# Attention stage of a two-layer hybrid block: sparse-branch operands made on GpSimd, and one product in place of two for the compressed branch

## The diff under test

The query columns are scaled when they are projected. The high and low halves of the sparse queries and keys and the gates' last step, which ScalarE and VectorE made, are made by GpSimd, in an order sorted by item number: the values after item 14's back, the keys at item 19, queries 0 to 2 at item 27, the gates at 30, query tile 3 at 34, tiles 4 to 7 at 38, 43, 45 and 55. The second load of queries moves, in the sync engine's queue, from behind the compression to between `w1` pieces 2 and 3; as before it waits for `q_low` 4, the low halves of four query tiles. For the compressed branch the low half of the exponentials is put in rows 64 to 127 of the tile that has the high half in rows 0 to 63, the values are doubled over the partitions, and one product with 128 rows takes the place of two with 64.

```diff
+                        scale = float(HD ** -0.5) if groups[g].parts[0][0] == COL["nq"] else 1.0
+                        act.activation(stage[...], acc[unit % 3][:]..., ACT.Copy, scale=scale).then_inc(s.taken, 1)
...
-        KEYS0 = first_item[4]
-        query_at = [first_item[6] - 2 + 2 * i if i < 4 else first_item[NL + NB * (i - 3)] for i in range(NT)]
+        VALUES, KEYS = at_item["back", 2] + 1, at_item["back", 3] + 1
+        GATES = at_item["back", 4] + 4
+        QUERIES = [at_item["back", 4] + 1] * 3 + [at_item["back", 5] + 1, OUT0 - 3, OUT0 + 2, OUT0 + 4, at_item["back", 10] + 1]
...
                     def load_queries(half):
                         if half:
                             sp.wait_ge(s.q_low, 4)
                         else:
-                            sp.wait_ge(s.k_high, 4)
                             sp.wait_ge(s.k_low, 2)
...
                     load_queries(0)
-                    for piece in range(2, PARTS):
+                    load_w1(2)
+                    load_queries(1)
+                    for piece in range(3, PARTS):
                         load_w1(piece)
                     sp.wait_ge(s.compressed, 1)
                     load_first_rows(sp, ahead, w)
-                    load_queries(1)
...
+                    def query_halves(i):
+                        here = raw_q[:, :, (i % 4) * P:(i % 4 + 1) * P]
+                        pool.wait_ge(s.q_loaded, 32 * (i // 4) + 32)
+                        pool.tensor_copy(q1[0:HD, :, tile_at(i)], here[0:HD]).then_inc(s.q_high, 1)
+                        pool.wait_ge(s.q_high, 2 * i + 1)
+                        pool.tensor_copy(q2[HD:P, :, tile_at(i)], here[HD:P]).then_inc(s.q_high, 1)
+                        pool.wait_ge(s.q_high, 2 * i + 2)
+                        pool.tensor_tensor(q1[HD:P, :, tile_at(i)], here[HD:P], q2[HD:P, :, tile_at(i)].bitcast(F32), ALU.subtract).then_inc(s.q_low, 1)
+                        pool.wait_ge(s.q_low, i + 1)
+                    def queries(i):
+                        query_rows(i)
+                        query_halves(i)
+                    def keys(b):
+                        pool.wait_ge(s.k_loaded, 32)
+                        pool.tensor_copy(k1[b][:], raw[:, b - 1, :]).then_inc(s.k_high, 1)
+                        pool.wait_ge(s.k_high, b)
+                        pool.tensor_tensor(k2[b][HD:P, :], raw[HD:P, b - 1, :], k1[b][HD:P, :].bitcast(F32), ALU.subtract).then_inc(s.k_low, 1)
...
+                    turns = [(at_item["back", g], finish, g) for g in range(len(groups))]
+                    turns += [(VALUES, values, 1), (VALUES, values, 2), (KEYS, keys, 1), (KEYS, keys, 2), (GATES, sigmoids, None), (OUT0, compressed_copies, None)]
+                    turns += [(QUERIES[i], queries, i) for i in range(NT)]
+                    finished = 0
+                    for _, make, n in sorted(turns, key=lambda turn: turn[0]):
+                        if make is not finish and finished:
+                            pool.wait_ge(s.written, finished)
+                        make(n)
+                        finished += make is finish
...
+                            if b == 0:
+                                mm = pe.matmul(out[:, g % 2, cols], value, eh[:, r, j * P:z * P], start=first, stop=last, skip_group_check=True)
+                                j = z
+                                continue
...
-                    def key_highs(b, half):        # ScalarE, four of 128x512 in a layer
-                    def query_highs(i):            # ScalarE, two of 64x512 for each tile
-                    def query_lows(i):             # VectorE, one of 64x512 for each tile
```

More of the change, by code:

```diff
@@ L1856, in take @@
                     elif by_features(g):
-                        act.activation(stage[:, t - 1:t + 1, :], acc[unit % 3][:].rearrange("p (a c) -> p a c", c=GW), ACT.Copy).then_inc(s.taken, 1)
+                        scale = float(HD ** -0.5) if groups[g].parts[0][0] == COL["nq"] else 1.0
+                        act.activation(stage[:, t - 1:t + 1, :], acc[unit % 3][:].rearrange("p (a c) -> p a c", c=GW), ACT.Copy, scale=scale).then_inc(s.taken, 1)
                     else:
@@ L2234, in attention @@
         identr, masks, mask_cmp = sbr("identr", [P, P]), sbr("masks", [P, 2, P]), sbr("mask_cmp", [P, NT, NK])
-        vm, v0 = sbr("vm", [P, NT, H, 2 * HD]), sbr("v0", [NK, 2 * HD])
+        vm, v0 = sbr("vm", [P, NT, H, 2 * HD]), sbr("v0", [P, 2 * HD])
         values_at = nc.sbuf_base
@@ L2349, in attention @@
         for i in range(NT):
-            assert last_unit[i] <= item_step[query_at[i]] < min(n for n, q in enumerate(units) if q.branch is not None and q.rows[0][1] == i)
+            assert last_unit[i] <= item_step[QUERIES[i]] < min(n for n, q in enumerate(units) if q.branch is not None and q.rows[0][1] == i)
         with ExitStack() as c1:
@@ L2405, in attention @@
                                        "mask_loaded", "small_loaded", "q_loaded", "u_ready", "compressed", "tanh_ready", "hid_ready", "cmp_ready",
-                                       "cmp_high", "cmp_low", "cmp_copied", "v0_high", "v0_low", "zeroed", "k_rows", "k_high", "k_low",
+                                       "cmp_high", "cmp_low", "cmp_copied", "v0_high", "v0_low", "v0_copied", "zeroed", "k_rows", "k_high", "k_low",
                                        "mask_copied", "v_high", "v_low", "gate_tanh", "gated", "gates_set", "q_zeroed", "q_rows", "q_high", "q_low"))
@@ new lines, in queries @@
+                    def queries(i):
[6 more added lines that the diff above has]
+                        pool.tensor_tensor(k2[b][HD:P, :], raw[HD:P, b - 1, :], k1[b][HD:P, :].bitcast(F32), ALU.subtract).then_inc(s.k_low, 1)
+                        pool.wait_ge(s.k_low, b)
@@ new lines, in sigmoids, with values @@
+                    def sigmoids(_):
+                        pool.wait_ge(s.gate_tanh, 1)
+                        pool.tensor_scalar(gates[:], gates[:], 0.5, 0.5, ALU.mult, ALU.add).then_inc(s.gated, 1)
+                        pool.wait_ge(s.gated, 1)
+                        pool.tensor_tensor(gates[:, :, :, 0], gates[:, :, :, 0], any_cmp[:].unsqueeze(2).to_broadcast([P, NT, H]),
+                                           ALU.mult).then_inc(s.gates_set, 1)
+                    def values(b):
+                        pool.wait_ge(s.t_loaded, 16)
+                        pool.wait_ge(s.k_turned, NT)
+                        here = raw_t[:, :, (b - 1) * HD:b * HD]
+                        pool.tensor_copy(v[b][:, :, 0:HD], here).then_inc(s.v_high, 1)
+                        pool.wait_ge(s.v_high, b)
+                        pool.tensor_tensor(v[b][:, :, HD:2 * HD], here, v[b][:, :, 0:HD].bitcast(F32), ALU.subtract).then_inc(s.v_low, 1)
@@ L2498, in finish, with compressed_copies @@
+                    def compressed_copies(_):
+                        pool.wait_ge(s.cmp_high, 1)
+                        pool.tensor_copy(k1[0][HD:P, 0:NCMP], k1[0][0:HD, 0:NCMP]).then_inc(s.cmp_copied, 1)
+                        pool.wait_ge(s.cmp_copied, 1)
+                        pool.wait_ge(s.v0_low, 1)
+                        pool.tensor_copy(v[0][HD:P, :], v[0][0:HD, :]).then_inc(s.v0_copied, 1)
+                        pool.wait_ge(s.v0_copied, 1)
                     def finish(g):
@@ L2545, in _ @@
                                                peT[:, i, g0 * 8:g0 * 8 + 8].unsqueeze(1).to_broadcast([P, NG, CMP_STRIDE // 2]), ALU.add).then_inc(s.u_ready, 1)
[L2546 to L2560, removed]
-                    pool.wait_ge(s.small_loaded, 64)
[L2562 to L2574, removed]
+                    pool.wait_ge(s.small_loaded, 64)
@@ L2627, in scores @@
                         if b is not None:
+                            pe.wait_ge(s.q_high, 2 * q.rows[0][1] + 2)
                             pe.wait_ge(s.q_low, q.rows[0][1] + 1)
@@ L2709, in values @@
                                 pe.wait_ge(s.cmp_low, 1)
-                                pe.wait_ge(s.v0_low, 1)
+                                pe.wait_ge(s.v0_copied, 1)
                         column = lambda p: (heads.index(p.head) * len(tiles) + tiles.index(p.tile)) * P
@@ L2818, in copy_out @@
                         act.activation(sumT[:], out[:, g % 2, :], ACT.Copy).then_inc(s.copied, 1)
-                    def key_highs(b, half):
-                        act.wait_ge(s.k_loaded, 32)
-                        cols = slice(half * 512, (half + 1) * 512)
-                        act.activation(k1[b][:, cols], raw[:, b - 1, cols], ACT.Copy).then_inc(s.k_high, 1)
-                    def query_highs(i):
[L2826 to L2830, removed]
                     for t in range(NT):
@@ L2849, in _ @@
                                 copy_out(g)
-                            if KEYS0 <= k < KEYS0 + 4:
-                                key_highs(1 + (k - KEYS0) // 2, (k - KEYS0) % 2)
                             if k == TOK0:
@@ L2854, in _ @@
```

(10 more changed lines are left out.)

## The program it belongs to

```python
def nsa(q, k_cmp_raw, v_cmp_raw, k_slc, v_slc, k_win, v_win, gate_logits, pe_k, w1_k, w2_k, pe_v, w1_v, w2_v):
    q = q.reshape(bsz, S, H, dk) * (dk ** -0.5)              # S 1024, H 4, dk 64
    gates = jax.nn.sigmoid(gate_logits.reshape(bsz, S, H, 3))
    def compress(u, pe, w1, w2):                             # 63 blocks of 32 tokens
        blocks = (u[:, cmp_tok] + pe).reshape(bsz, n_cmp, NSA_CMP_LEN * u.shape[-1])
        return jax.nn.silu(blocks @ w1) @ w2
    k_cmp, v_cmp = compress(k_cmp_raw, ...), compress(v_cmp_raw, ...)
    ...                                                      # per block of 128 queries:
    p_c = softmax(q k_cmp + position bias, masked);  o_c = p_c v_cmp
    p_s = softmax(q k_slc + position bias, masked);  o_s = p_s v_slc
    p_w = softmax(q k_win + position bias, masked);  o_w = p_w v_win
    return gates[0] * o_c + gates[1] * o_s + gates[2] * o_w
```

## Where the time went without the edit

| what | value |
|---|---|
| time, median of 3 (lowest to highest) | 2809.41 us (2807.69 to 2812.56) |
| profiled execution: its time, its span | 2807.09 us, 2805.1 us |
| busy share of the span: TensorE, VectorE, ScalarE, GpSimd | 94%, 68%, 45%, 11% |
| TensorE busy from 465 to 493 us (compression, first layer) | 28.00 of 28.00 us |
| TensorE busy from 493 to 560 us (first sparse tiles), granted clock | 53.61 of 67.00 us, 0.82 |
| granted clock at 510 to 516, 516 to 522, 522 to 528 us | 0.98, 0.50, 0.67 |
| TensorE busy in these three | 3.90, 3.47, 5.97 of 6 us |
| `w1` loads, 256 KB, issue to landing: alone; behind a load of queries | 2.8 to 3.0 us; 5.1 to 5.2 us |
| a load of queries (512 KB), issue to landing | 7.4 us |

### One profiled run, no edit

How to read it: one execution, slowest core, us unless ns; L and a number is a source line. 1 busy time by engine, 2 the same in 40 slices (tenths; PEclk the granted TensorE clock), 3 DMA queues, 4 the chain that set the end, 5 groups by cost and what they waited for, 6 DMA issues and landing times. The chain is left out here.

```text
span 2805.1 us, 39312 instructions
## 1 busy us (share of the span) xinstructions
PE 2642.5 (94%) x14644; PEld 2262.9 (81%) x14644; DVE 1894.5 (68%) x2990; ACT 1265.9 (45%) x2311; POOL 310.0 (11%) x304
## 2 busy tenths in 40 slices
PE   5999999888989999999999999897899899999998
PEld 5899868777867887888888998786778688878886
DVE  5654556576787776686956444666766877758778
ACT  3332246676355555333333222566643555544332
POOL 3121223111000000000012122221110000000001
PEclk9999999899999999999999999999999999999999
DMA  4223343102325455997721332430032354479865
GB/s 167 72 69 85 102 109 76 31 1 83 102 67 173 140 158 174 376 325 252 252 75 50 79 101 81 111 91 1 1 127 84 98 165 149 141 259 370 288 230 205
DMA packets 256707, 387.11 MB, mean 138 GB/s; under 512 B 40776, under 2 KB 129288, under 8 KB 256520
## 3 DMA queue, kind: packets, MB, share of 16 engines
q1 hardware_dynamic: 256520, 384.61, 42.3%
HBM read 287.73 MB, written 96.83 MB: 137 GB/s over the span
## 5 line engine op out<-in xcount | busy, mean ns | idle before, releaser
L2914 DVE TENSOR_TENSOR att_el<-att_ET,att_eh 128x512 fp32r<-128x512 f32 (+1 forms) x228 | 151.5, 670 | 108.1 <-ACT att_eh L2812 106.8
L657 POOL TENSOR_TENSOR norm_rstd<-norm_var,norm_power 128x1 f32<-128x1 f32 x32 | 29.2, 914 | 1464.3 <-DVE norm_var L616 1464.3
L1642 PE MATMUL mix_acc<-mix_whi,x_hi 128*128 128x256 f32 (+1 forms) x640 | 185.4, 290 | 0.0
L1017 PE MATMUL dense_tr<-mlp_w,mlp_a 128*128 128x512 f32 x448 | 175.2, 391 | 6.2 <-DVE mlp_w L1317 6.2
L1644 PE MATMUL mix_acc<-mix_whi,x_lo 128*128 128x256 f32 (+1 forms) x640 | 180.0, 281 | 0.0
L1643 PE MATMUL mix_acc<-mix_wlo,x_hi 128*128 128x256 f32 (+1 forms) x640 | 179.9, 281 | 0.0
L2812 ACT ACTIVATE att_eh<-att_ET 128x512 fp32r<-128x512 f32 (+1 forms) x228 | 131.6, 585 | 102.2 <-PE att_ET L2689 101.9
L1019 PE MATMUL dense_tr<-mlp_w,mlp_a 128*128 128x512 f32 x448 | 174.4, 389 | 0.0
L1018 PE MATMUL dense_tr<-mlp_w,mlp_a 128*128 128x512 f32 x448 | 174.4, 389 | 0.0
L1017 PE MATMUL dense_acc<-mlp_w,mlp_a 128*128 128x512 f32 x448 | 174.3, 389 | 0.0
L1018 PE MATMUL dense_acc<-mlp_w,mlp_a 128*128 128x512 f32 x448 | 174.3, 389 | 0.0
(11 more groups left out here) (443 smaller groups left out, 7766.2 us busy)
## 6 DMA issues: line engine op xcount, KB each, us to landing
mlp_w_raw<-w_mlp SPq DMA_DIRECT2D x124, 512.0 KB, 6.0
blocks<-h SPq DMA_DIRECT2D x32, 1792.0 KB, 8.7
mlp_a_raw<-blocks SPq DMA_DIRECT2D x72, 512.0 KB, 4.5
mlp_raw<-w_mlp SPq DMA_DIRECT2D x66, 512.0 KB, 5.9
ahead<-w_in SPq DMA_DIRECT2D x20, 1024.0 KB, 6.8
mlp_temp<-blocks SPq DMA_DIRECT2D x38, 512.0 KB, 4.6
residual<-h SPq DMA_DIRECT2D x32, 512.0 KB, 4.1
h<-residual SPq DMA_DIRECT2D x32, 512.0 KB, 7.5
```

The source lines that it names most:

```text
L1017: pe.matmul(out, ah, wh, start=(ch == 0 and k == 0), stop=False, skip_group_check=True)
L1642: pe.matmul(out, xh, whi[b][:, k, 0:n], start=(k == 0), stop=False)
L2914: dve.tensor_tensor(el[0:kw, k % RING, cols], ET[0:kw, nth[x] % 2, cols], eh[0:kw, k % RING, cols].bitcast(F32), ALU.subtract).then_inc(s. ...
```

## Measured

Run time stayed within half a per cent, up by 0.33%.

The changed kernel takes 2820.77 us (median of 7 runs, 2814.11 to 2824.84) against 2809.8 us before (7 runs, 2807.48 to 2813.18). The ratio is 1.0033, with a 95% interval from 1.0021 to 1.0044: slower by about 11 us. The profiled execution took 2814.11 us, the shortest of the seven, with a span of 2812.2 us and a granted clock of 0.978, where the other six list 0.974 to 0.976; its differences from the kernel before are therefore on the small side.

The account below looks back on a forecast made before the run. TensorE was taken to bound the compression and to wait for VectorE and ScalarE in the sparse tiles. The sum was 2809.4 + 24 - 16 = 2817 us, with a range from 2800 to 2830 us.

Parts of the forecast that it names:

- the order of one queue: Sync engine's queue: piece 3's weights stand behind the second query load, which waits for query tile 3; TensorE loses this fully.
- The stand: TensorE ahead of compression piece 3: about 10 us lost in each layer, with weights landing near 487 us.
- group 5: GpSimd's finish of this group, after which query tile 3 begins: forecast to end at 475.8 us.
- the landing: Piece 3's weights, issued by about 481.7 us, land 5.1 us later if they queue behind queries as piece 2's did.
- Tile 3: GpSimd's memset, three copies and a subtraction for this query tile: about 3.8 us with waits, ending at 479.6 us.
- The clock: TensorE in the compression after its idle time: a few us at the clock's lower level, estimated at 2 us more.
- The loss: TensorE's idle time and slower clock in the compression: about +24 us over two layers.
- the gain: One compressed product less for each tile, plus freed key and query work: about -16 us over two layers.
- the direction: Whole kernel: slower by over 0.2% had chance 0.58, within 0.2% 0.20, faster by over 0.2% 0.22.
- The gain by the single product: Compressed branch in the sparse tiles: one product less for each of eight tiles, 8 x 0.39 = 3.1 us a layer.
- The gain by the moved work: Sparse tiles: VectorE no longer stands for ScalarE's query halves (9.9 us); freed key and query work credited about 5 us a layer.
- The wait that had been named: TensorE's waits for low halves ahead of the turning back, in the sparse tiles: 11.2 us, of which only part was credited.

## Review

### Why the prediction was right, and where its terms were off

**The main cause, the order of one queue, was named ahead.** The prediction said that the weights of compression piece 3 would stand behind the second load of queries, which waits for GpSimd's fourth query tile, and that TensorE, which has no gap in the compression, would lose that time in full. The trace after shows TensorE idle for 12.2 us in each layer ahead of piece 3, until these weights land. With the load put behind the weights and nothing else altered, the kernel takes 2778.07 us instead of 2820.77 us: the place of the load costs 42.7 us. With the load moved ahead in the old kernel, the time rises from 2810.48 to 2842.9 us, without any of GpSimd's new work. So the changed kernel is 11 us slower because this loss of about 43 us outweighs a gain of about 32 us by the rest of the change.

The Trainium skill, "DMA: Bandwidth & Descriptors", in "Queues, rings and completion order", says that on each DMA engine the descriptors of such a queue are consumed in ring order. The trace agrees as far as it reaches: the weights, issued 1.3 us behind the queries, took 7.5 and 7.6 us to land, against 2.8 to 3.0 us alone in the kernel before.

**The stand was taken as 10 us and is 12.25 us, since the weights landed more slowly.** The prediction let the scaling and storing of group 5 end, added GpSimd's work on query tile 3, the issues and 5.1 us for the landing, and set the end of this chain against TensorE's coming to piece 3. Both came 4.4 to 4.5 us earlier than forecast, and so this cancels: group 5 was finished at 471.3 us and not at 475.8 us, and TensorE came to piece 3 at about 472.6 us and not at 477 us. One part of this head start is that TensorE waited 0.8 us instead of 3.6 us for ScalarE's exponentials between the start of attention and the compression. Tile 3 took 3.9 us, where 3.8 us had been put, and the issues behind it about the 2 us that had been put. The landing took 7.5 to 7.6 us, where 5.1 us had been put, and this makes up the difference. The 5.1 us had been read from one pair of weight loads behind two loads of queries; now the six loads of pieces 3 to 5 were issued together behind them. The old kernel with the load moved ahead has the same six together, and there the first two took 7.4 and 7.5 us. That their number is what slows them was not tested by itself.

**The clock was taken as 2 us a layer and took more.** After the stand the granted clock is 0.50, which is 1.2 GHz, and the two pieces behind it take 3.68 and 3.51 us where the same products take 2.06 and 2.02 us with the load moved back. From the first piece held back to the last, the changed kernel loses 17.3 us in the first layer's profile, 12.2 us by the stand and 5.1 us by the clock; in the second layer the clock takes 5.8 us. The Trainium skill, "TensorE: Matmul & The Clock Gate", in "HAM oscillation — how this bites in real kernels", describes such a course in a thin matrix product: a wait for a DMA throttles the engine, and the next piece of work starts at the low clock. The trace agrees, with 0.50 from 480 to 492 us after a stand that began at 472.6 us.

**The loss was summed to 24 us and is about 43 us; the gain was summed to 16 us and is about 32 us.** Both terms were too small, by 19 and 16 us, and the errors nearly cancel. That 2817 us lies so close to the measured 2820.77 us is luck, and the direction hung on the same small difference; that the queue would hold back the weights and TensorE stand in full was reasoned. Of the loss, two profiled layers show 36.3 us (the spans 2812.2 and 2775.9 us); the rest lies between the medians, as the profiled run of the changed kernel was its shortest and had the highest granted clock of the seven.

**The gain by the single product was sized well.** Eight products of 0.39 us in each of two layers, 6 us, were credited. With this part alone the old kernel gains 5.3 us (0.9968 to 0.9989).

**The gain by the moved work was mis-sized.** It was credited with 5 us a layer, part of TensorE's waits for VectorE's low halves. With the moved work alone, and the load behind the weights, the kernel takes 2789.35 us against 2811.2 us, 11 us a layer. The wait that had been named fell little, from 11.2 to 9.8 us; the waits for ScalarE's exponentials fell by 4.0 us and those for VectorE's sums by 1.7 us. I had looked at one wait of TensorE and not at all those that an emptier ScalarE and VectorE shorten. In the first layer's attention, 10.6 us shorter in the profile, TensorE stands 7.9 us less and works 2.7 us less on the same products, at a granted clock of 0.97 instead of 0.95. Whether this higher clock belongs to the moved work is open, as the kernel with the single product alone also shows 0.97.

### What to carry to other kernels

In an in-order load queue a wait is a wait for everything behind it: before a load is moved up, look at what its own condition hangs on and when the loads behind it are needed. A stand of a busy TensorE can cost more than its length: after each of the four traced here (7.8 or 12.2 us, two kernels with two layers each) the products ran at the granted clock 0.50, which cost another 5.0 to 10.9 us. When a change both gains and loses, undo one line at a time: here one load, put elsewhere, turned 11 us slower into 32 us faster.

### What the runs showed that was not expected

The slow clock lasted unequally long after equal stands. In the old kernel with the load moved ahead TensorE stood 7.8 us in each layer. In the first the clock stayed at 0.50 up to 504 us and was 1.00 only from 510 us, 26 us after its return, with TensorE shown busy throughout; in the second it was 1.00 from 1898 us, 12 us after its return. The clock cost 10.9 us in the one and 5.0 us in the other. In the changed kernel's first layer TensorE stood 12.25 us, and the clock was back at 1.00 from 498 us, 13 us after its return, at a cost of 5.1 us. So the longer stand is not the dearer one here; why the clock stays low longer in one layer is left open.

GpSimd's subtraction of two 64x512 operands took 1276 ns, where VectorE took about 690 ns for one of the same size that also scaled an operand. In the changed kernel it is the last part of query tile 3, for which the loads wait, and so it lies in the chain that ends in the stand. With the load behind the weights none of TensorE's waits in the first layer's attention names GpSimd, and the kernel is 32 us faster than before all the same. The Trainium skill, "GPSIMD Engine Reference", in "Elementwise — side-by-side cycle accounting", gives 1.96 for the ratio of the two engines in an addition of a longer operand; here it is 1.85.
